# A two-block transformer kernel on one Trainium2 core: shared-expert products, router norm and start-up loads reordered

### Which function is being tuned?

```python
def swiglu(h, wg, wu, wd):
    return (jax.nn.silu(h @ wg) * (h @ wu)) @ wd

def moe_ffn(h, router_w, router_bias, w_gate, w_up, w_down, s_gate, s_up, s_down):
    ...
    scores = jax.nn.sigmoid((hf @ router_w).astype(jnp.float32))
    sel = scores + router_bias.astype(jnp.float32)
    grp_score = lax.top_k(sel.reshape(t, N_GROUPS, N_EXPERTS // N_GROUPS), 2)[0].sum(-1)
    _, grp_idx = lax.top_k(grp_score, TOPK_GROUPS)
    ...
    _, top_idx = lax.top_k(jnp.where(exp_keep, sel, -jnp.inf), TOP_K)
    ...
    out = lax.map(expert_block, (slot_tok.reshape(n_blocks, MOE_BLOCK), block_exp))
    weighted = (out.reshape(n_slots, d) * slot_w[:, None]).astype(h.dtype)
    routed = jnp.zeros((t + 1, d), h.dtype).at[slot_tok].add(weighted)[:t]
    return (routed + swiglu(hf, s_gate, s_up, s_down)).reshape(bsz, n, d)

# in first_block: the input of the routed part is modulate(rmsnorm(x, g_ffn), sh2, sc2);
# in each later layer the first product's input is modulate(rms_norm(x, attn_pre_g), ...)
```

### What was edited?

In the routed part: the squares of two of the four token tiles move from ScalarE to VectorE, the scaled copies of two tiles from VectorE to ScalarE, and the eight evacuations of hT are split between both engines over four PSUM banks. The router's products follow hT at once; the transposes of the token rows come after them, are evacuated by ScalarE, and stand around the first shared products. The shared gate and up of columns half 0 stay under the router's chain; those of half 1 go behind pass 0's gate and up product, and the shared down product goes behind pass 1's. VectorE's weights of the slots go behind pass 0. The shared gate and up weights lie in another buffer (`SH`), so that GpSimd's gathers need no longer wait for `sg_mm`. In the mixers the identity alone is loaded first, the small vectors go to ScalarE's queue, and the rest of the constants come after four weight tiles. In the layers the identity and the vectors are loaded ahead of the first weight tile and the other constants behind, the norm comes first on VectorE, ScalarE and TensorE, and lambda and the angles later.

```diff
--- before.py
+++ after.py
@@ -390,30 +390,29 @@
             pe_.wait_ge(w_loaded[slot_of[n]].sem, 16 * loads_of(n))
             return slot(n)
 
-        ld_const, ld_x, ld_ctx, ld_vec, ld_gate, ld_bc = (sig(n) for n in ("ld_const", "ld_x", "ld_ctx", "ld_vec", "ld_gate", "ld_bc"))
+        ld_ident, ld_const, ld_x, ld_ctx, ld_vec, ld_gate, ld_bc = (sig(n) for n in ("ld_ident", "ld_const", "ld_x", "ld_ctx", "ld_vec", "ld_gate", "ld_bc"))
         stored = sig("stored")
         N_VEC, N_BC = 6 + TAPS + 2, 5
         CB2 = NTAPS * 4
         dtb, alog = S[:, 48:56], S[:, 56:64]
 
         def loads_sp(sp):
-            sp.dma_start(K[:, :], consts).then_inc(ld_const.sem, ld_const.up(16))
+            sp.dma_start(K[:, AK_ID:AK_TRI], consts[:, AK_ID:AK_TRI]).then_inc(ld_ident.sem, ld_ident.up(16))
             sp.dma_start(x3, x_in.rearrange("(t p) d -> p t d", p=P)).then_inc(ld_x.sem, ld_x.up(16))
             sp.dma_start(c3, ctx_in.rearrange("(t p) d -> p t d", p=P)).then_inc(ld_ctx.sem, ld_ctx.up(16))
 
+        def loads_act(act):
             def vec(r, src):
                 n = src.shape[0] // P
-                sp.dma_start(VR[r % P:r % P + n, r // P * P:r // P * P + P], src.rearrange("(r p) -> r p", p=P)).then_inc(ld_vec.sem, ld_vec.up(16))
+                act.dma_start(VR[r % P:r % P + n, r // P * P:r // P * P + P], src.rearrange("(r p) -> r p", p=P)).then_inc(ld_vec.sem, ld_vec.up(16))
             for r, src in ((V_MOD, b_mod[0:D]), (V_MOD + 8, b_mod[D:2 * D]), (V_GMIX, g_mix), (V_C, c), (V_CC, c_ctx), (V_CFB, cf_b)):
                 vec(r, src)
             for j in range(TAPS):
                 vec(V_CONV + 12 * j, conv_w[j, :])
 
             j0 = CF_TAPS // 2 - (GROWS - 1)
-            sp.dma_start(VR[0:NTAPS * 4, P:2 * P], cf_w[j0:j0 + NTAPS, :].rearrange("j (r p) -> (j r) p", p=P)).then_inc(ld_vec.sem, ld_vec.up(16))
+            act.dma_start(VR[0:NTAPS * 4, P:2 * P], cf_w[j0:j0 + NTAPS, :].rearrange("j (r p) -> (j r) p", p=P)).then_inc(ld_vec.sem, ld_vec.up(16))
             vec(P + CB2, c_2)
-
-        def loads_act(act):
             for dst, src in ((NG, norm_g), (LG, cf_ln_g), (LB, cf_ln_b)):
                 n = src.shape[0]
                 act.dma_start(dst[:, :], src.rearrange("(a n) -> a n", a=1).to_broadcast([P, n])).then_inc(ld_bc.sem, ld_bc.up(16))
...
@@ -1417,6 +1418,8 @@
         def _(sp):
             loads_sp(sp)
             for n in range(len(tiles)):
+                if n == 4:
+                    sp.dma_start(K[:, AK_TRI:AK_COLS], consts[:, AK_TRI:AK_COLS]).then_inc(ld_const.sem, ld_const.up(16))
                 if n == len(tiles) - 2:
                     sp.wait_ge(w_used.sem, 10)
                     later.load(sp, 0)
@@ -1587,6 +1590,7 @@
         x3 = X[:, :].rearrange("p (t d) -> p t d", t=NT)
         sh3 = SH[:, :].rearrange("p (t d) -> p t d", t=NT)
         xn = XN[:, :].rearrange("p (t d) -> p t d", t=NT)
+        SQV = HT[:, 2 * D:4 * D]
         hT = HT[:, :].rearrange("p (k t) -> p k t", k=KD)
         rw = RW[:, :].rearrange("p (k e) -> p k e", k=KD)
         ident, strict, ones = K[:, BK_ID:BK_ID + P], K[:, BK_STRICT:BK_STRICT + P], K[:, BK_ONES:BK_ONES + P]
@@ -1626,38 +1630,59 @@
 
 
         sq, rs_s, xn_s, fin_sq, fin_rs = sig("sq"), sig("rs"), sig("xn"), sig("fin_sq"), sig("fin_rs")
-        nturn = Turn(nc, ctx, "norm_m", [PS[:, b, :] for b in (6, 7)], ident)
+        sq_v, xn_a = sig("sq_v"), sig("xn_a")
+        eturn = Turn(nc, ctx, "even_m", [PS[:, b, :] for b in (6, 7)], ident)
+        oturn = Turn(nc, ctx, "odd_m", [PS[:, b, :] for b in (4, 5)], ident)
         rturn = Turn(nc, ctx, "rows_m", [PS[:, b, :] for b in (6, 7)], ident)
         rows_stored = sig("rows_stored")
 
         def norm_act():
-            for t in range(NT):
+            for t in range(2):
                 act_.activation(HT[:, t * D:(t + 1) * D], x3[:, t, :], ACT.Square, accum_out=ms[:, t:t + 1]).then_inc(sq.sem, sq.up())
+            act_.wait_ge(rs_s.sem, 1)
+            for t in range(2, NT):
+                act_.activation(xn[:, t, :], x3[:, t, :], ACT.Copy, scale=rs[:, t:t + 1]).then_inc(xn_a.sem, xn_a.up())
+            act_.wait_ge(mod_cols.sem, 1)
+            for k in range(1, KD, 2):
+                bank = oturn.bank(act_)
+                act_.activation(hT[:, k, :], bank, ACT.Identity, scale=MC[:, 8 + k:9 + k], bias=MC[:, k:k + 1]).then_inc(oturn.copied.sem, oturn.copied.up())
+
+        def rows_act():
+            for n in range(2 * NT):
+                bank = rturn.bank(act_)
+                act_.activation(XN[:, n * 512:(n + 1) * 512], bank, ACT.Copy).then_inc(rturn.copied.sem, rturn.copied.up())
 
         def norm_pool():
-            pool_.wait_ge(sq.sem, NT)
+            pool_.wait_ge(sq.sem, 2)
+            pool_.wait_ge(sq_v.sem, 2)
             pool_.tensor_scalar(rs, ms[:, 0:NT], 1.0 / D, EPS, ALU.mult, ALU.add).then_inc(own_g.sem, own_g.up())
             pool_.wait_ge(own_g.sem, own_g.n)
             pool_.tensor_tensor(rs, rs, minus_half, ALU.pow).then_inc(rs_s.sem, rs_s.up())
 
+        def squares_dve():
+            for t in range(2, NT):
+                dve_.tensor_tensor_reduce(SQV[:, (t - 2) * D:(t - 1) * D], x3[:, t, :], x3[:, t, :], 1.0, 0.0, ALU.mult, ALU.add,
+                                          ms[:, t:t + 1]).then_inc(sq_v.sem, sq_v.up())
+
         def norm_dve():
             dve_.wait_ge(rs_s.sem, 1)
-            for t in range(NT):
+            for t in range(2):
                 dve_.tensor_scalar(xn[:, t, :], x3[:, t, :], rs[:, t:t + 1], None, ALU.mult).then_inc(xn_s.sem, xn_s.up())
             dve_.wait_ge(mod_cols.sem, 1)
+            for k in range(0, KD, 2):
+                bank = eturn.bank(dve_)
+                dve_.tensor_scalar(hT[:, k, :], bank, MC[:, 8 + k:9 + k], MC[:, k:k + 1], ALU.mult, ALU.add).then_inc(eturn.copied.sem, eturn.copied.up())
+
+        def norm_pe():
+            pe_.wait_ge(xn_s.sem, 2)
+            pe_.wait_ge(xn_a.sem, 2)
             for k in range(KD):
-                bank = nturn.bank(dve_)
-                dve_.tensor_scalar(hT[:, k, :], bank, MC[:, 8 + k:9 + k], MC[:, k:k + 1], ALU.mult, ALU.add).then_inc(nturn.copied.sem, nturn.copied.up())
-            for n in range(2 * NT):
-                bank = rturn.bank(dve_)
-                dve_.tensor_copy(XN[:, n * 512:(n + 1) * 512], bank).then_inc(rturn.copied.sem, rturn.copied.up())
-
-        def norm_pe():
-            pe_.wait_ge(xn_s.sem, NT)
-            for k in range(KD):
-                nturn.pe([(xn[:, t, k * P:(k + 1) * P], slice(t * P, (t + 1) * P)) for t in range(NT)])
-            pe_.wait_ge(nturn.copied.sem, KD)
-            for n in range(2 * NT):
+                (oturn if k % 2 else eturn).pe([(xn[:, t, k * P:(k + 1) * P], slice(t * P, (t + 1) * P)) for t in range(NT)])
+            pe_.wait_ge(eturn.copied.sem, KD // 2)
+            pe_.wait_ge(oturn.copied.sem, KD // 2)
+
+        def rows_pe(a, b):
+            for n in range(a, b):
                 t, half = n // 2, n % 2
                 rturn.pe([(hT[:, 4 * half + j, t * P:(t + 1) * P], slice(j * P, (j + 1) * P)) for j in range(4)])
 
@@ -1895,6 +1920,7 @@
 
         def ranks_pe():
             pe_.wait_ge(ro_rank.sem, 1)
+            pe_.wait_ge(rturn.copied.sem, 2 * NT)
             pe_.matmul(order_p, ones[0:NE, :], OR[0:NE, :], start=True, stop=True).then_inc(ro_order.sem, ro_order.up())
             pe_.wait_ge(ro_nob.sem, 1)
             pe_.matmul(PS[0:NE, 6, 0:1], strict[0:NE, 0:NE], nob, start=True, stop=True).then_inc(ro_before.sem, ro_before.up())
@@ -1909,17 +1935,18 @@
             mm.then_inc(ro_tab.sem, ro_tab.up())
 
 
+        SH_BANK = (2, 3, 6, 7)
         sg_mm, sg_silu, sg_a, sd_mm, sd_ev = (sig(n) for n in ("sg_mm", "sg_silu", "sg_a", "sd_mm", "sd_ev"))
-        shw = GY[:, 0:4096].rearrange("p (m k n) -> p k m n", k=KD, m=2)
+        shw = SH[:, :].rearrange("p (m k n) -> p k m n", k=KD, m=2)
         shd = GY[:, 4096:6144].rearrange("p (k n) -> p k n", k=2)
         sa = SAS[:, 0:2 * 512].rearrange("p (c t) -> p c t", c=2)
         sa_sig = SAS[:, 1024:2048].rearrange("p (c t) -> p c t", c=2)
 
-        def shared_pe(c, m):
+        def shared_pe(c, m, k0=0, k1=KD):
             pe_.wait_ge(ld_sh.sem, 16 * 3)
-            for k in range(KD):
-                mm = pe_.matmul(PS[:, 2 + 2 * c + m, :], shw[:, k, m, c * P:(c + 1) * P], hT[:, k, :], start=k == 0, stop=k == KD - 1)
-            if m == 1:
+            for k in range(k0, k1):
+                mm = pe_.matmul(PS[:, SH_BANK[2 * c + m], :], shw[:, k, m, c * P:(c + 1) * P], hT[:, k, :], start=k == 0, stop=k == KD - 1)
+            if m == 1 and k1 == KD:
                 mm.then_inc(sg_mm.sem, sg_mm.up())
 
         def shared_down_pe():
@@ -1932,17 +1959,18 @@
                     mm = pe_.matmul(PS[:, 6 + n % 2, :], sa[:, c, t * P:(t + 1) * P], shd[:, c, half * 512:(half + 1) * 512], start=c == 0, stop=c == 1)
                 mm.then_inc(sd_mm.sem, sd_mm.up())
 
```

(128 more changed lines are left out.)

### What did one profiled run look like?

How to read it: one execution, slowest core, us unless ns; L and a number is a source line. 1 busy time by engine, 2 the same in 40 slices (tenths; PEclk the granted TensorE clock), 3 DMA queues, 4 the chain that set the end, 5 groups by cost and what they waited for, 6 DMA issues and landing times.

```text
span 3112.8 us, 40518 instructions
## 1 busy us (share of the span) xinstructions
PE 2766.4 (89%) x16475; PEld 1787.8 (57%) x16475; DVE 1328.4 (43%) x2724; ACT 668.0 (21%) x1526; POOL 244.5 (8%) x368
## 2 busy tenths in 40 slices
PE   6998888899788898659978889999999879899998
PEld 3545787454333333324455558888844545588887
DVE  3643455462111111154743557754448345433343
ACT  2134223101111111012220433310023214333100
POOL 0000000001111111111110011100012100100000
PEclk9999999999899999879998999999999989999999
DMA  6104444158999998551101026532121010122320
GB/s 224 55 28 165 156 144 178 46 204 326 421 394 400 419 395 345 194 232 41 42 28 55 28 87 222 214 120 92 68 107 42 28 54 28 54 82 82 107 102 27
DMA packets 146382, 469.88 MB, mean 151 GB/s; under 512 B 15341, under 2 KB 28299, under 8 KB 120087
## 3 DMA queue, kind: packets, MB, share of 16 engines
q1 hardware_dynamic: 126383, 416.29, 35.1%
q0 software_dynamic: 18912, 50.36, 4.3%
q10 hardware_dynamic: 904, 0.66, 0.1%
HBM read 460.90 MB, written 26.28 MB: 157 GB/s over the span
## 4 chain that ended last, share of the span: by engine, by line
PE 43%; DVE 9%; ACT 2%; issue 1%; POOL 0%; SPq 0%; DMA 0%; DVEq 0%; ACTq 0%; POOLq 0%
PE ps_l L2598 37%; PE ps_l L3109 2%; DVE pT_notsel_l L3086 1%; DVE small_l L3084 1%; PE ps_l L76 1%; PE ps_l L3311 1%; DVE pT_notsel_l L3076 1%; DVE small_l L3428 0%; PE ps_l L3191 0%; PE ps_l L159 0%; DVE pT_notsel_l L2834 0%; ACT work_l L3172 0%; PE ps_l L3763 0%; DVE x L2836 0%; ACT arena_l L2926 0%
## 5 line engine op out<-in xcount | busy, mean ns | idle before, releaser
L2598 PE MATMUL ps_l<-ring_l,hT_l 128*128 128x512 f32 (+3 forms) x1536 | 592.4, 530 | 26.0 <-ACT arena_l L2926 13.1
L2598 PEld LDWEIGHTS ps_l<-ring_l,hT_l 128*128 128x128 f32 x1536 | 289.2, 198 | 240.4 <-issue 181.2
L2119 PE MATMUL ps_m<-w_m,gatheredT_m 128*64 128x512 f32 (+1 forms) x784 | 294.3, 645 | 50.8 <-issue 48.2
L2598 PE MATMUL ps_l<-hT_l,ring_l 128*128 128x256 f32 (+1 forms) x1088 | 267.3, 397 | 4.2 <-ACT gla_l L2928 1.4
L2598 PEld LDWEIGHTS ps_l<-hT_l,ring_l 128*128 128x128 f32 x1088 | 208.5, 193 | 45.5 <-issue 10.1
L2598 PE MATMUL ps_l<-ring_l,arena_l 128*128 128x256 f32 x1024 | 224.3, 379 | 0.7 <-ACT arena_l L168 0.7
L2598 PEld LDWEIGHTS ps_l<-ring_l,arena_l 128*128 128x128 f32 x1024 | 194.4, 190 | 28.0 <-ACT arena_l L168 1.6
L2119 PEld LDWEIGHTS ps_m<-w_m,gatheredT_m 128*64 128x64 f32 (+1 forms) x784 | 103.5, 164 | 178.9 <-issue 176.3
L2232 DVE TENSOR_TENSOR silu_m<-silu_m,ps_m 128x256 f32<-128x256 f32 x42 | 17.7, 421 | 374.6 <-ACT silu_m L2184 374.6
L369 PE MATMUL ps_a<-arena_a,ring_a 128*128 128x512 f32 (+2 forms) x496 | 170.0, 519 | 0.9 <-DVE arena_a L517 0.9
L2119 PE MATMUL ps_m<-hT_m,gatheredT_m 128*64 128x512 f32 (+1 forms) x272 | 132.5, 644 | 15.9 <-issue 15.6
(11 more groups left out here) (592 smaller groups left out, 4033.2 us busy)
## 6 DMA issues: line engine op xcount, KB each, us to landing
ring_l<-in_mlp_w SPq DMA_DIRECT2D x32, 2048.0 KB, 8.1
w_m<-in_exp_w_gate SPq DMA_DIRECT2D x49, 1024.0 KB
w_m<-in_exp_w_up SPq DMA_DIRECT2D x49, 1024.0 KB
w_m<-in_exp_w_down SPq DMA_DIRECT2D x49, 1024.0 KB, 13.3
ring_a<-in_mod_w SPq DMA_DIRECT2D x12, 2048.0 KB, 9.0
pT_notsel_l<-in_mod_w POOLq DMA_DIRECT2D x24, 1024.0 KB, 5.7
ring_a<-in_w_mod SPq DMA_DIRECT2D x9, 2048.0 KB, 9.2
hT_m<-in_exp_w_gate SPq DMA_DIRECT2D x17, 1024.0 KB
```

Of the source, the lines that this page charges most:

```text
L2119: mm = pe_.matmul(PS[h * rows:(h + 1) * rows, 2, :], hg[s % 2][:, k, h * rows:(h + 1) * rows], gu_w[w][:, k, :, :], start=k == 0, stop=k = ...
L2598: mm = pe_.matmul(out, lhsT, rhs, start=start, stop=stop, **group)
```

### How fast was the old version?

| what | value |
|---|---|
| TensorE busy over the span | 2766.4 us (89%) |
| VectorE / ScalarE busy | 1328.4 us (43%) / 668.0 us (21%) |
| 676 to 710 us: TensorE busy, DMA share | 30.45 of 34.00 us, 0.24 |
| 710 to 750 us: TensorE busy, DMA share | 39.68 of 40.00 us, 0.89 |
| 800 to 900 us: TensorE busy, DMA share, rate | 82.15 of 100.00 us, 1.00, 409 GB/s |
| slot table written by VectorE | 677.21 to 677.41 us |
| router's mask done, table's first one-hot step starts | 653.87 us, 666.04 us |
| first gather issued, time of its kind to landing | 684.57 us, 6.1 us |
| shared down weights (the last of the three shared loads): issued, to landing | 617.02 to 621.03 us, 12.3 us |
| store of h_rows: issued, to landing | 632.28 us, 24.9 us |
| first gate and up product of pass 0 / of pass 3 | 702.26 us / 734.07 us |
| layers' stage begins | 1367.58 us |
| layers: first load of w_in issued, such loads to landing | 1368.57 us, 9.7 to 14.2 us |

### What was expected?

The prediction took the stages to run one after another, with TensorE busy 89% of the span but waiting at the starts that change. Its terms summed as 3131 - 6 + 4 - 12 = 3117 us, range 3094 to 3138 us.

### Did it help?

Change in run time: -0.54%.

The changed kernel took 3101.30 us in the median (3097.64 to 3110.47, 12 runs) against 3115.91 us for the kernel before over the same study (3111.73 to 3144.23, 12 runs). The recorded ratio is 0.9946, with a 95% interval of 0.9930 to 0.9961: about 17 us (12 to 22), or half a per cent, faster. The profiled execution of the changed kernel took 3104.68 us, with a span of 3102.9 us and a mean granted clock of 0.951, as before.

The account below looks back on a forecast made before the run.

Parts of the forecast that it names:

- the layers' start (12 us gained): Start of the layers: with the vectors loaded first, the first product comes earlier, 12 us saved and nothing taken back.
- the routed part (4 us lost): Routed part: earlier table and pass 0 but later pass 3; stage ends 0 to 6 us later, taken as 4 lost.
- the mixers' start (6 us gained): Start of the mixers: with the vectors on another queue, the first weight tile is issued about 6 us earlier, 6 us saved.
- the new limit: Layers' start: the first weight tile, issued near 1372 us and landed near 1381 us, then limits the first product.
- with vectors first: Layers' start: vectors no longer land behind 3.6 MB of constants and weights, 12 us saved.
- The table was to come 6 us earlier: Routed part: about 6.5 us of the router's 10 us earlier start survive, table at 671 instead of 677 us.
- pass 0 was forecast for 679 us: Routed part: after the exposed gather, pass 0 starts near 679 instead of 702 us.
- pass 3 for 739 us: Routed part: pass 3 comes at 679 + 31.8 + 28.2 = 739 us, against 734 us before.
- The reason given: Routed part: 28 us of shared products stand between pass 0's and pass 3's products; half 1's gate and up were half hidden before.
- wait for the last shared load until 633 us: Routed part: the first shared product waits for the last shared load, near 633 us; about 6.5 of 10 us survive.
- the prediction had 6.1 us: Routed part: the gather, 6.1 us, is exposed behind the table and TensorE idles through it before pass 0.

### Why was the prediction right, and where it missed?

The prediction was 3117 us, from a median of 3131 us (three runs) for the kernel before: 14 us less, within 1%. The time fell to 3101.30 us from 3115.91 us, recorded ratio 0.9946 (0.9930 to 0.9961), about 17 us. That lies inside the range of 3094 to 3138 us. Of the three terms, the layers' start (12 us gained) came as forecast; the routed part (4 us lost) came right at its marks, partly because errors cancelled; and the mixers' start (6 us gained) was mis-sized.

**The main cause of the gain is the start of the two layers.** The first product there starts 12.78 us into the stage instead of 25.20. With only this part of the change the kernel ran at a ratio of 0.9966 (0.9947 to 0.9985) to the kernel before, 10.6 us (4.7 to 16.5) faster, and the layers' stage as a whole lasted 1731.21 to 1738.54 us in four traces with it, against 1745.22 and 1745.25 us in two without. The prediction gave this 12 us, with the first weight tile as the new limit, landed near 13 us into the stage. The chain of waits of the changed kernel (start us, us, what) shows just that; the tile is the wait that ends last:

```profile
1375.30 8.82 DMA ring_l<-in_w_in
1384.16 15.47 PE ps_l L2638 x32
```

The prediction spoke only of the loads, "with vectors first". That is half of the mechanism, and the smaller half: with the new loads but lambda and the angles still ahead of the norm, the first product came at 23.44 us; with the new order of work but the old loads, at 17.66 us. Before, VectorE could not begin its norm until lambda's rows, the last small transfer of all, had landed, and then did 4 us of lambda and angles first (VectorE in the kernel before; the second row is the first of its norm):

```profile
1382.30 0.18 DVE L2656 CUSTOM_DVE_ANT_0 lamrows_l<-lamrows_l 1x32 f32<-1x32 f32 x1 [21.79 <-DMA wa_l<-in_gla_wa]
...
1386.28 2.72 DVE L2768 TENSOR_SCALAR pT_notsel_l<-x,small_l 128x1024 f32<-128x1024 f32 x4
```

Only with both halves does the early landing reach the product.

**The mixers' start was the mis-sized term: 6 us forecast, about 2 us there.** The prediction took the earlier issue of the first weight tile (8.85 us to 2.18 us) for an earlier arrival. The tile was then 19.4 us on its way instead of 14.7, behind x and ctx, and the first product moved from 23.69 to 21.74 us (21.34 to 21.95 us over six traces with this start, 23.56 to 23.69 us over three with the old one). Most of what was gained is the 864 KB of constants that no longer run ahead of the tile: an estimate is 2.1 us, at the 409 GB/s that the kernel before moved from 800 to 900 us. With those constants put back ahead of the tile, and only the small vectors left on the other queue, the product started at 23.19 us: the term that the prediction had priced at 6 us, the vectors' move, was worth 0.5 us. The Trainium skill's page "DMA: Bandwidth & Descriptors", section "Issuing engines are not separate DMA queues", says that transfers started by the scalar, sync or gpsimd engine run on the same 16 DMA engines and interleave. The traces agree: the tile that was issued 6.7 us earlier was 4.7 us longer on its way, and the vectors' move alone gave 0.5 us for an issue 6.2 us earlier. The 2 us can't be found in the length of the mixers' stage: three executions of the old code took 602.96, 608.88 and 609.73 us, six of the new 603.04 to 609.33 us.

**The routed part was forecast right in its marks.** The table was to come 6 us earlier and came 6.18 us earlier; pass 0 was forecast for 679 us and started at 679.16; pass 3 for 739 us and started at 739.06, 5 us later than before, and the stage lasted 3.35 us longer, against 4 forecast. The marks are firm, but the agreement of the stage's length is luck in part: over six traces with the new routed part it lasted 758.80 to 765.91 us, against 758.50 and 758.70 us before, 3.5 us more in the mean and as little as 0.1 us. The reason given also held: the shared products that used to run under the table's chain (7.1 us of gate product), and the gather's wait, now lie between the table and pass 3. With the shared down product left out, pass 3 came 13.45 us and the stage's end 13.41 us earlier. With one shared gate product put back under the chain, pass 3 came 3.87 us and the stage's end 5.73 us earlier, at a ratio to before of 0.9931 (0.9906 to 0.9955). What is shown is the later pass 3, by 4.0 to 4.9 us in each of the six. That the whole stage loses by it is likely but not shown: timed by itself this part of the change gave a ratio of 0.9999 (0.9976 to 1.0021), which neither shows a loss nor excludes it.

**Two steps inside that part missed and cancelled.** The prediction had the first shared product wait for the last shared load until 633 us. It started at 630.72 us, right behind the first transposes. The step that failed is a reading of times to landing: the prediction counted 12.3 us from the end of the load's issue at 621.03 us, as the note below the table of the kernel before says of such times. They fit only when counted from its start. In the changed kernel the load was issued at 617.33 us with 13.3 us to landing, which gives 630.63 us; and the mixers' first tile, issued from 2.18 to 2.65 us with 19.4 us to landing, gives 21.58 us, just ahead of its product at 21.74 us, where counting from the end would put it behind.

The same order then lost about 3 us that the prediction had not seen: from the first product of the counts to the written table 26.4 us passed instead of 23.5, in step with a lower granted clock of TensorE (0.66 and 0.65 from 645 to 660 us and 0.50 from 666 us on, against 0.86, 0.76 and 1.00 from 653 to 676 us before). The products that give every token its position took 3.88 us instead of 2.60, and the last 24 products of the table 5.39 us, where groups of 12 before them took 1.56 us each. Position products, first before, then in the changed kernel:

```profile
655.85 2.60 PE L1893 MATMUL ps_m<-route_m,consts_m 128*128 128x64 f32 x20
```

```profile
647.22 3.88 PE L1918 MATMUL ps_m<-route_m,consts_m 128*128 128x64 f32 x20
```

The gather then held TensorE until 4.7 us after the table, where the prediction had 6.1 us, which made up for the slower transposes behind it. The windows of the changed kernel (start and end, us, busy time of PE, PEld, DVE, ACT and POOL with their instructions, granted TensorE clock, DMA share, GB/s):

```profile
660.00:666.00 6.00, 3.57 (x26) 3.28 (x27) 6.00 (x20) 0.52 (x1) 0.00 (x0) 0.92 0.01 1
666.00:672.00 6.00, 4.94 (x24) 4.74 (x23) 3.05 (x15) 0.00 (x0) 0.00 (x0) 0.50 0.00 0
672.00:676.00 4.00, 0.00 (x0) 0.00 (x0) 0.27 (x1) 0.00 (x0) 2.70 (x3) 0.50 0.14 31
676.00:679.00 3.00, 1.95 (x8) 1.57 (x8) 0.68 (x1) 0.60 (x1) 0.61 (x1) 0.50 0.28 70
679.00:682.00 3.00, 2.84 (x4) 1.32 (x5) 0.01 (x1) 0.00 (x0) 0.99 (x1) 0.50 0.34 79
682.00:688.00 6.00, 6.00 (x19) 2.89 (x18) 0.00 (x0) 0.24 (x1) 0.00 (x0) 0.99 0.11 44
```

A granted 0.50 is the lower of the two levels, 1.2 GHz. The engine was busy 3.57 of 6 us before it fell, worked at the lower level through the last products of the table, then stood still for 5.40 us waiting for the gather, and rose again under pass 0's products, which took 8.56 us instead of 7.10. The Trainium skill's page "TensorE: Matmul & The Clock Gate", section on the HAM clock gate, says that a gate sets the array's clock by how busy it has been. These windows are in line with it, but busy time as the profile counts it does not tell the whole: at the counts the clock fell from 0.99 (645 to 648 us) to 0.50 (648 to 651 us) though TensorE had been busy 2.71 of 3 us, with small products.

**What stays open.** The terms as the traces show them, +3.35 in the routed part, -12.42 at the layers' start and about -2 in the mixers, add up to -11 us; the timed ratio says -17 (-12 to -22). Executions of one code differ by up to 7 us in each of the three stages, so a sum over two traces can be off by that much, and no further cause is claimed. The mixers' part alone was never timed: the layers' part alone gave 10.6 us and the routed part alone nothing that could be resolved, so the times by themselves leave room for some us more from the mixers than the 2 us at their first product.

### What carries over to other kernels?

An earlier issue helps only as far as fewer bytes run ahead of the transfer: count the bytes, not the place in the queue. At a stage's start look at both what lands late and what the first engine does before it takes it, since here either half alone gave 1.8 or 7.5 us and both gave 12.4. Before moving filler work off a serial chain, ask which later work it will stand in front of: under a chain that another engine sets, 7.1 us of products made the table only 1.7 us later, while behind the first pass of a stream that waits for TensorE 14 us of products made pass 3 13.4 us later.

### What did the runs show of the hardware?

- The same mixers' code took between 602.96 and 609.73 us in the profiled executions, with a mean granted clock of 0.98 and 0.97 in those two. Short dips of the granted clock fall at other places each time: in the kernel before it was 0.50 from 328 to 332 us and 1.00 from 484 to 488 us, in the changed one 1.00 and 0.57. A gain of 2 us at the start of such a stage can't be read from its end.
- Nine small loads (0.5 to 8 KB) issued one by one left the DMA engines at 8 to 25 GB/s for about 3 us with 2 MB of weights waiting to be issued behind them; 1556 KB more in front of them delayed the weights by 1.7 us only.
- After 5.4 us without work TensorE took 1.95 us for eight transposes that otherwise take 1.04 us, and 8.56 to 9.90 us for products that otherwise take 7.10 us. The granted clock had been 0.50 before that wait in one trace and 1.00 in another.
- A load's time to landing ends where the waiting product starts when it is counted from the start of the issue: 2.18 + 19.4 = 21.58 us against 21.74 us, and 8.85 + 14.7 = 23.55 us against 23.69 us in the kernel before.
